# A hybrid decoder layer: the first phase's loads, idle transposes, constants and norms in another order

### What does this kernel compute?

```python
hn = rms_norm(h, attn_norm_gain)                      # (1, 2048, 1024)
qa, ka, va, qb, kb, vb = split(hn @ w_in)             # 8 A heads on 2 kv heads; 8 B heads, all of 64
qa, ka, qb, kb = (rope(rms_norm(t, gain), cos, sin) for t in (qa, ka, qb, kb))
oa = banded_attention(qa, ka, va, 127, sinks)         # causal window of 128
ob = dilated_attention(qb, kb, vb)                    # windows 128, 512, 2048 with strides 1, 4, 16, mixed by softmax denominators
h = h + concat(oa, ob) @ w_out
hn = rms_norm(h, mlp_norm_gain)
h = h + square(relu(hn @ w_up)) @ w_down              # 4096 hidden
```

### What was edited?

The loads of each half of x tile 0 are issued before the weight halves of pieces 0 and 1. The idle transposes are 24 ahead of all steps and 30, 14 and 4 in the list of steps, instead of 54 and three times 12; both halves of x tile 0 are turned before chunk 0. The squares of tile 1 are summed on VectorE. The head constants are loaded ahead of the first columns of x, and prepared before the second half of chunk 3 instead of in the second gap of unit 0. In unit 0 the norms, their roots, the copies of chunks 5 and 6 and the splits of x sit in other gaps; in the tail a norm and some transposes change places.

```diff
-WARM_UP, KEEP_WARM = 54, 12
+WARM_UP = 24
...
-SUMMED_DVE = (3,)
+SUMMED_DVE = (1, 3)
...
-LATE_READS = CHUNKS_A + Q_TILES
+LATE_READS = CHUNKS_A
...
-    steps += [("scale", 0), ("scale", 1), ("begin", 0), ("begin", 1), begin, ("warm",), ("chunk", 0, 0), ("warm",)]
-    steps += [("piece", 0), ("piece", 1), rest, ("warm",), ("squares", 0), turn_x(1)[0], ("chunk", 0, 1)]
-    steps += [("x_inv", 0), turn_x(1)[1], ("weigh", 2)]
-    steps += [("chunk", 1, 0), ("read", 0), ("squares", 1)] + turn_x(2) + [("x_inv", 1), ("squares", 2), ("chunk", 1, 1)]
-    begin, rest = turn_x(3)
-    steps += [("squares", 3), ("chunk", 2, 0), begin, ("read", 1), rest, ("x_inv", 2), ("weigh", 3), ("chunk", 2, 1), ("piece", 2)]
-    begin, rest = turn_x(4)
-    steps += [("chunk", 3, 0), begin, ("read", 2), rest, ("squares", 4), ("weigh", 4), ("chunk", 3, 1), ("piece", 3), ("x_inv", 3)]
-    steps += [("chunk", 4, 0), ("read", 3), ("weigh", 5), ("chunk", 4, 1)]
+    steps += [("scale", 0), ("scale", 1), ("begin", 0), begin, ("begin", 1), ("warm", 30), rest, ("warm", 14), ("chunk", 0, 0)]
+    steps += [("piece", 0), ("piece", 1), ("warm", 4), ("squares", 0), turn_x(1)[0], ("squares", 1), ("x_inv", 0), ("chunk", 0, 1)]
+    steps += [turn_x(1)[1], ("chunk", 1, 0)]
+    begin, rest = turn_x(2)
+    steps += [begin, ("read", 0), rest, ("x_inv", 1), ("weigh", 2), ("squares", 2), ("chunk", 1, 1)]
+    steps += [("squares", 3), ("chunk", 2, 0), ("read", 1)] + turn_x(3) + [("x_inv", 2), ("weigh", 3), ("chunk", 2, 1), ("piece", 2)]
+    steps += [("chunk", 3, 0), ("read", 2)] + turn_x(4) + [("squares", 4), ("constants",), ("weigh", 4), ("chunk", 3, 1), ("read", 3), ("piece", 3), ("x_inv", 3)]
+    steps += [("chunk", 4, 0), ("weigh", 5), ("chunk", 4, 1)]
...
-        norms = {6: ("q", u, 0), 15 if u == 0 else 13: ("k_b", u, 0), 21 + (u + 1 == UNITS): ("k_b", u, 4)}
+        norms = {5 if u == 0 else 6: ("q", u, 0), 18 if u == 0 else 13: ("k_b", u, 0), 21 + (u + 1 == UNITS): ("k_b", u, 4)}
         if u == 0:
-            for k, j in enumerate(range(TURNED, TILES)):
-                g[2 * k + 4].append(("x_split", j))
-                g[2 * k + 5].append(("squares", j))
-            g[0] += [("piece", 4), ("read", CHUNKS_A - 1), ("piece", 5)]
-            g[1] += [("norm", 0), ("constants",)]
-            g[2] += [("read", CHUNKS_A), ("norm_root", 0), ("norm", 1)]
-            g[3].append(("norm_root", 1))
-            g[4].insert(0, ("read", CHUNKS_A + 1))
-            for at, b in ((10, 4), (16, 5)):
+            for at, j in zip((2, 4, 6, 9, 11, 13), range(TURNED, TILES)):
+                g[at].append(("x_split", j))
+                g[at + 1].append(("squares", j))
+            g[0] += [("piece", 4), ("read", CHUNKS_A - 1), ("norm", 0)]
+            g[1] += [("piece", 5), ("norm_root", 0), ("norm", 1)]
+            g[2].insert(0, ("norm_root", 1))
+            for at, b in ((8, 4), (16, 5)):
...
-            g[14] += turn_group("q", 0, 0, 1)
+            g[14].insert(0, *turn_group("q", 0, 0, 1))
...
-            g[12] += turn_group("q", u, 0, 1)
+            g[12 + (u + 1 == UNITS)] += turn_group("q", u, 0, 1)
...
         for at, group in norms.items():
-            g[at].insert(0, ("norm", GROUP_AT[group]))
-            if u and at == 6:
+            g[at].insert(0 if u or at < 18 else len(g[at]), ("norm", GROUP_AT[group]))
+            if u == 0 and at == 5:
+                g[6].append(("norm_root", GROUP_AT[group]))
+            elif u and at == 6:
                 g[8].append(("norm_root", GROUP_AT[group]))
...
-    tail = [("norm", GROUP_AT["k_b", u, 8]), ("turn_m", 0, 1), ("norm_root", GROUP_AT["k_b", u, 8]), ("turn_m", 1, 1)]
+    tail = [("turn_m", 0, 1), ("norm", GROUP_AT["k_b", u, 8]), ("turn_m", 1, 1), ("norm_root", GROUP_AT["k_b", u, 8])]
...
-    tail += out[1][:-3] + [("turn_h", 0, 0), out[1][-3], ("turn_h", 0, 1), ("turn_m", 1, 2)]
-    tail += out[1][-2:] + [("h", 1), ("up", 0), ("turn_h", 1, 0), ("turn_h", 1, 1), ("up", 1)]
+    tail += out[1][:-3] + [("turn_h", 0, 0), out[1][-3], ("turn_m", 1, 2), out[1][-2], ("turn_h", 0, 1)]
+    tail += out[1][-1:] + [("h", 1), ("up", 0), ("turn_h", 1, 0), ("turn_h", 1, 1), ("up", 1)]
...
             for cols, x_sem, w_sems in ((FIRST, x_begun, w_begun), (REST, x_landed[0], w_landed)):
+                sp.dma_start(x_tile("rows", 0)[:, cols], x[0][:, cols]).then_inc(x_sem, 16)
                 for w in range(2):
                     sp.dma_start(stage[:, w, cols], w_in[w][:, cols]).then_inc(w_sems[w], 16)
-                sp.dma_start(x_tile("rows", 0)[:, cols], x[0][:, cols]).then_inc(x_sem, 16)
...
+            sp.dma_start(head_rows[:], head_consts.to_broadcast([P, 4 * HD + HEADS_A])).then_inc(const_landed, 16)
             load_x("columns", 5)
-            sp.dma_start(head_rows[:], head_consts.to_broadcast([P, 4 * HD + HEADS_A])).then_inc(const_landed, 16)
...
-            def keep_warm():
-
-                for _ in range(KEEP_WARM):
+            def keep_warm(count):
+
+                for _ in range(count):
                     nc.tensor.transpose(o_ps[:, 0, 0:P], ident[:], ident[:])
```

### What does the profiler show before the change?

One profiled execution on the slowest core, in us unless ns is written; L12 is line 12 of the kernel. 1 busy time (PEld: TensorE's weight loads), 2 busy tenths in 40 slices (PEclk: granted clock), 3 DMA queues, 4 the chain that ended last, 5 costly groups with the idle time before them and its releaser, 6 DMA issues. The chain is left out here.

```text
span 504.3 us, 9483 instructions; the slowest of 8 cores (502.6 to 504.3 us)
## 1 busy us (share of the span) xinstructions
PE 489.4 (97%) x3619; PEld 463.0 (92%) x3619; DVE 306.5 (61%) x591; ACT 246.5 (49%) x464; POOL 130.7 (26%) x280
## 2 busy tenths in 40 slices
PE   8999689999999999999999999999999999999996
PEld 8999689999999999998998888999889998999885
DVE  6567675877349664487677557365555555555553
ACT  4566753644344633456464451554545445454540
POOL 2376867454335460344405000000000000000000
PEclk9999999999999999999999999999999999999999
DMA  6954922211004010032220510576555556556512
GB/s 181 314 182 120 292 72 82 84 44 43 1 1 126 2 43 2 1 125 85 84 85 1 165 46 1 146 233 202 182 196 171 192 184 198 177 174 201 178 75 83
DMA packets 17757, 60.23 MB, mean 119 GB/s; under 512 B 2224, under 2 KB 2480, under 8 KB 17712
## 3 DMA queue, kind: packets, MB, share of 16 engines
q1 hardware_dynamic: 17712, 59.63, 37.3%
HBM read 58.57 MB, written 1.05 MB: 118 GB/s over the span
## 5 line engine op out<-in xcount | busy, mean ns | idle before, releaser
L1139 PE MATMUL proj_ps<-w_hi,xT_hi 128*128 128x256 f32 x456 | 133.8, 293 | 1.6 <-DVE v_a L978 0.7
L1141 PE MATMUL proj_ps<-w_hi,xT_lo 128*128 128x256 f32 x456 | 129.4, 284 | 0.0
L1140 PE MATMUL proj_ps<-w_lo,xT_hi 128*128 128x256 f32 x456 | 129.3, 284 | 0.0
L1358 DVE TENSOR_TENSOR w_lo<-w_stage,w_hi 128x1024 fp32r<-128x1024 f32 x60 | 73.6, 1226 | 31.8 <-ACT w_hi L1335 31.7
L1139 PEld LDWEIGHTS proj_ps<-w_hi,xT_hi 128*128 128x128 f32 x456 | 87.6, 192 | 2.9 <-issue 1.6
L1140 PEld LDWEIGHTS proj_ps<-w_lo,xT_hi 128*128 128x128 f32 x456 | 87.7, 192 | 0.1
L1141 PEld LDWEIGHTS proj_ps<-w_hi,xT_lo 128*128 128x128 f32 x456 | 87.6, 192 | 0.0
L1335 ACT ACTIVATE w_hi<-w_stage 128x1024 fp32r<-128x1024 f32 x60 | 63.2, 1053 | 30.7 <-PE s_ps L1407 28.4
L1256 PE MATMUL up_ps<-xT_hi,w_hi 128*128 128x256 f32 (+1 forms) x272 | 76.5, 281 | 0.3 <-PEq L362 0.3
L1258 PE MATMUL up_ps<-xT_hi,w_lo 128*128 128x256 f32 (+1 forms) x272 | 76.5, 281 | 0.0
L1257 PE MATMUL up_ps<-xT_lo,w_hi 128*128 128x256 f32 (+1 forms) x272 | 76.5, 281 | 0.0
(11 more groups left out here) (143 smaller groups left out, 921.8 us busy)
## 6 DMA issues: line engine op xcount, KB each, us to landing
w_stage<-w_up_in SPq DMA_DIRECT2D x32, 512.0 KB, 3.3
w_stage<-w_down_in SPq DMA_DIRECT2D x32, 512.0 KB, 4.0
w_stage<-w_in_in SPq DMA_DIRECT2D x16, 512.0 KB, 5.0
w_stage<-w_out_in SPq DMA_DIRECT2D x8, 512.0 KB, 3.8
probs<-x_in SPq DMA_DIRECT2D x6, 512.0 KB, 7.4
mix<-x_in SPq DMA_DIRECT2D x4, 512.0 KB, 10.1
w_stage<-w_in_in SPq DMA_DIRECT2D x4, 256.0 KB, 5.6
v_b<-x_columns_in SPq DMA_DIRECT2D x2, 512.0 KB, 7.7
```

What stands on the lines that cost most here:

```text
L1139: nc.tensor.matmul(out, xT_hi[:, t, k, :], hi[:, :, k, :], start=(k == 0), stop=False)
L1140: nc.tensor.matmul(out, xT_hi[:, t, k, :], lo[:, :, k, :], start=False, stop=False)
L1141: ins = nc.tensor.matmul(out, xT_lo[:, t, k, :], hi[:, :, k, :], start=False, stop=(k == KT - 1))
L1358: nc.vector.tensor_tensor(w_lo[:, slot, :], stage[:, k % STAGES_2, :], w_hi[:, slot, :].bitcast(F32), ALU.subtract).then_inc(w_lo_done, 1)
```

### How fast was the old version?

| what | value |
|---|---|
| measured time, median (lowest) | 508.29 us (506.0) |
| the profiled execution | 506.04 us |
| its span on the slowest core, 0 | 504.3 us (cores: 502.6 to 504.3) |
| TensorE busy | 489.4 us, 97% |
| VectorE, ScalarE, GpSimd busy | 306.5, 246.5, 130.7 us |
| DMA | 60.23 MB, 119 GB/s mean |
| granted TensorE clock, mean of cores | 0.991 to 0.996 |

### Faster or slower?

The kernel needs nearly the same time, 0.32% less.

The kernel takes 506.34 us after the change, against 507.92 us before (medians of 22 runs each). The ratio is 0.9968, interval 0.9956 to 0.9980: 1.6 us faster, where about 5 were forecast, and just outside the range. The profiled execution took 506.17 us.

What follows compares the result with a forecast made beforehand. The prediction took TensorE to bound the kernel, busy 489 of 504 us. It summed 4.5 us from the norms and 1 us from the clock to about 5 us, from 506 to 508 us before: 502 us, range 499 to 506.

Steps and rivals of the forecast that it cites:

- The start: At the kernel's start: first half chunk begins near 13 us, second near 15.7 instead of 17.55, giving about 1.5 to 2 us.
- The large term: At the 58 us stall: GpSimd's chain of norms begins near 37 and ends near 57.6 us, about 4.5 us earlier.
- a shorter wait would pay: At 58 us: TensorE's wait of 4.12 us shrinks to 1 to 2 us, and 62.16 moves to about 57.7 us.
- The two savings share one chain: At 58 us: TensorE asks 2 us earlier too, so a wait of 1 to 2 us for GpSimd stays.
- The clock: Behind the 58 us stall: granted clock averages 0.89 over 15 us, 1.7 us worth; about 1 us comes back.
- The slower case: At the start: later weights leave TensorE idle at 7 to 13 us, clock 1.2 GHz, norms reading late copies: 511 us.
- The tail: At the kernel's end: the tail, with the later order of norms, is worth some tenths either way.

### Why was the prediction wrong?

About 5 us were forecast, nearly all from one wait: at 58 us TensorE stands still until GpSimd has normed and rotated q, the queries of A, for 4.1 us before and still 3.2 to 3.4 after. The main cause of the outcome is elsewhere: the change gains 1.6 us, and all of it comes from the new start, where x is loaded first, both halves of its first tile are turned before the first products, and fewer idle transposes are made. With only this start the kernel before took 0.9962 of its time; with everything but this start, the kernel after took 1.0003. The rest of the change, constants, norms and copies, moved waits about and saved nothing that shows: from the start of chunk 1 (the second of the token tiles that are projected) to TensorE's last matmuls the profiles show 479.2 us before and 479.2 us after.

The second point below rests on four lines, all on core 0: the squares for GpSimd's first norm, its root and the last of the constants before, and those squares after:

```profile
39.48 0.55 DVE L1005 TENSOR_TENSOR squares<-own_rows 128x384 f32<-128x384 f32 x1
41.09 0.21 ACT L753 ACTIVATE g_root<-g_ln 128x6 f32<-128x6 f32 x1
41.22 0.17 DVE L989 TENSOR_SCALAR head_rows<-head_rows 128x8 f32<-128x8 f32 x1
...
37.36 1.50 DVE L1004 TENSOR_TENSOR squares<-own_rows 128x384 f32<-128x384 f32 x1
```

- **The start, forecast at 1.5 to 2 us, was right in size.** TensorE begins chunk 1 at 19.4, 19.5 and 19.8 us (medians of eight cores) in three profiles with the old start, and at 17.8 to 18.9 us in five with the new one as it stands: 19.6 against 18.3 in the mean, and 21.3 against 19.8 for the last core. On core 0 the details were off: the first products began at 14.6 us instead of 13, and the second half at 17.0 instead of 15.7. The second half of x was turned only at 12.4 us with 14 idle transposes behind it, which ended at 14.5, and VectorE, which could scale the first weights at 10.9 us and not at 7.2, had their remainders ready at 14.6. Which part of the start pays was not taken apart. Between the halves of chunk 0 there are 20 idle transposes of 0.12 us less, 2.4 of the 2.6 us by which that stretch shrank, so the old order of loads with fewer idle transposes stays a rival that was not run.
- **The large term failed: the norms would begin 4.5 us earlier, near 37 us, with the constants early and the first norm a gap earlier.** The prediction read GpSimd's idle time of 4.39 us, put down to the constants, as time the constants cost. The profile names only the releaser that came last. In the same trace the root of the first norm was ready at 41.30 us (41.09 and 0.21), and the constants, in VectorE's queue right behind that norm's sums, at 41.39. With the constants alone moved early, GpSimd still stood idle for 4.38 us, now released by the root. The norm's earlier place bought little either. After the change its squares began 2.1 us earlier, but they took 1.50 instead of 0.55 us beside a scaling of weights on GpSimd (36.55 to 38.45 us), and the norms began at 40.31 us, 1.2 us earlier on core 0, half of that from the start. From the start of chunk 1 to the first norm took 22.1 us before and 21.5 after, and the chain of norms then grew from 20.6 to 21.1 us (medians of eight cores). So from chunk 1 to the transpose of q it is 42.7 us before and 42.7 after.
- **That a shorter wait would pay was wrong too, as the schedule stood.** With the gains and the rotation of q left out the wait for q vanished and q was turned 3.5 us earlier, but the kernel took 0.9966, no better than the change's 0.9968. TensorE then waited 2.9 us for an exponential that stood in ScalarE's queue behind the root of the next norm. With that norm moved behind the first exponentials as well the time fell, to 0.9918; that norm moved alone was not run. The waits stand one behind the other, and the change itself had moved the next norm there, between the second and the third exponential: TensorE's wait for an exponential is 1.7 us (median of eight cores), where it was 0.7.
- **"The two savings share one chain" was wrong in its sense.** The prediction let an earlier TensorE find a longer wait for GpSimd at 58 us. GpSimd's chain hangs on the same start, so it moves along: with 16 more idle transposes ahead of chunk 0 the wait for q stayed at 3.35 us (3.3 after the change), and the time rose by about 2 us over the change's.
- **The clock, forecast to give 1 us back, gave none that shows.** From 60 to 75 us the granted clock was 0.77 to 0.89 on the eight cores before and 0.89 to 1.00 after; the slowest core still waits 3.3 us for q and has 0.89 there. Against it stand the longer waits for an exponential: from the transpose of q to the next one of normed heads took 25.2 us before and 25.9 after.
- **The slower case came in part, on the slowest core.** It was that TensorE stands idle at 7 to 13 us and its clock falls to 1.2 GHz under the first chunks, for 511 us. On core 0 TensorE waited 1.7 us for x and the clock stayed at 1.00. On core 5 it waited 2.15 us, the clock was at 0.50 from 10 to 12 us, and the 30 idle transposes took 5.11 us instead of 3.44; the first products ran at the full clock again. The old start meets this too: put back in the kernel after, it left TensorE waiting 2.46 us for x on core 0, the slowest, where the clock averaged 0.60 from 12 to 14 us and 12 idle transposes took 2.77 us, the next 12 1.47.
- **The tail, forecast at some tenths either way, was right.** From the end of unit 0, at about 88 us, TensorE needs 0.2 us less up to its last matmuls (medians of eight cores).

The early constants are not worthless by themselves: alone, in the kernel before, they shortened the stretch behind the start of chunk 1 by 1.0 us, and put back late in the kernel after they lengthened it by 1.6 us. The timed intervals don't separate either from nothing. Something among the other moves takes about as much back; the new wait of 1.2 us for a weight remainder is a candidate, but which move it is wasn't isolated.

### What carries over to other kernels?

A releaser in a profile says what came last, not what it cost: before an idle time is booked as a gain, look for the next condition of the same instruction and when it was met; here it was met 0.1 us earlier. Engines that walk one list of steps form chains in which the waits stand one behind another, so take away the first wait in a trial, by leaving work out, and see which wait takes its place before tuning for it. A saving at the very start reaches the end when the later chains hang on it, as GpSimd's norms do here.

### What did the runs show of the hardware?

VectorE and GpSimd hold each other up. In the kernel before, the constants' product on VectorE ran while GpSimd stood idle; after, it ran while GpSimd scaled weight pieces. The two timelines, core 0, before:

```profile
41.05 0.26 DVE L988 TENSOR_TENSOR head_rows<-head_rows 128x96 f32<-128x96 f32 x1
```

and after, VectorE and then GpSimd:

```profile
28.40 1.23 DVE L919 TENSOR_TENSOR w_lo<-w_stage,w_hi 128x1024 fp32r<-128x1024 f32 x1 [1.05 <-ACT w_hi L692]
...
31.57 1.84 DVE L987 TENSOR_TENSOR head_rows<-head_rows 128x96 f32<-128x96 f32 x1
...
28.49 4.81 POOL L813 TENSOR_TENSOR w_stage<-w_stage,attn_gains 128x1024 f32<-128x1024 f32 x2
...
36.55 1.90 POOL L813 TENSOR_TENSOR w_stage<-w_stage,attn_gains 128x1024 f32<-128x1024 f32 x1
```

The same small product took 1.84 instead of 0.26 us; it ended at 33.41 us, with the second scaling (33.30). The other way round, the two scalings took 4.81 us where one took 1.90. That is not the constants' doing, for in the kernel before they took 4.80; the first began beside a remainder on VectorE (28.40 us, 1.23 us). So a stretch in which one engine stands idle is no free place for work if the other one streams then. The Trainium skill, GPSIMD Engine Reference, section "1. Specifications", says that GpSimd shares its interfaces to the on-chip memory with VectorE and contends with Vector instructions that have two inputs there or run in a two-port mode; these rows agree.

The first loads are uneven over cores. With the start alone on the kernel before, the first half of x was turned at 6.4 us on core 0 and 8.5 us on core 3, and chunk 1 began between 17.1 and 21.1 us on the eight cores of one execution. On the last of them, core 2, TensorE waited 2.67 us for the second half of x, and its granted clock was 0.50 from 14 to 16 us. The slowest core sets the time, and this spread of 4 us is more than the change gains.
